# Larger x loads, regrouped PSUM banks at the handover, an earlier key store and another tail, in a hybrid attention block on 8 cores

**Trace summary.** The page is one execution under the profiler, slowest core; times in us unless marked ns, Lnnn a source line. Parts: engine busy times, 40 slices in busy tenths (PEclk is TensorE's granted clock), DMA queues, the critical chain, the costliest instruction groups (busy, mean ns, idle before and its releaser), DMA issues.

```text
span 655.9 us, 15236 instructions; the slowest of 8 cores (647.1 to 655.9 us)
## 1 busy us (share of the span) xinstructions
PE 605.6 (92%) x4858; PEld 590.7 (90%) x4858; DVE 442.3 (67%) x867; ACT 297.9 (45%) x552; POOL 44.6 (7%) x114
## 2 busy tenths in 40 slices
PE   0999899999999999988699999998999999999991
PEld 0799899999999999988699999998999999999990
DVE  1887346655657568656367888568897777777754
ACT  3773023333242332211355768284776555566533
POOL 1000211011031200005000000000000000000000
PEclk9999799999999999989699999999999999999996
DMA  7968564455645542229699972362366565555302
GB/s 204 291 203 201 135 200 141 139 154 172 168 145 176 141 147 62 68 68 241 167 276 286 295 241 82 96 218 66 114 203 226 167 197 180 182 185 181 108 1 64
DMA packets 64277, 108.01 MB, mean 165 GB/s; under 512 B 5928, under 2 KB 44744, under 8 KB 62664
## 3 DMA queue, kind: packets, MB, share of 16 engines
q1 hardware_dynamic: 63624, 105.99, 55.1%
q10 hardware_dynamic: 576, 1.05, 0.8%
HBM read 86.67 MB, written 20.35 MB: 163 GB/s over the span
## 4 chain that ended last, share of the span: by engine, by line
PE 79%; DMA 6%; DVE 4%; ACT 3%; issue 3%; SPq 3%; DVEq 0%; ACTq 0%
PE kv_v L1143 13%; PE mlp_units L151 5%; PE mlp_units L150 5%; PE mlp_units L149 5%; PE kv_k L149 5%; PE kv_k L151 4%; PE kv_k L150 4%; PE mlp_y L150 4%; PE mlp_y L149 4%; PE mlp_y L151 4%; PE fox_o L149 2%; PE fox_o L150 2%; PE fox_o L151 2%; DMA q_parts<-own_out_hl 2%; PE kv_steps L1241 2%
## 5 line engine op out<-in xcount | busy, mean ns | idle before, releaser
L1143 PE MATMUL kv_v<-all_parts,attention_x_parts 128*128 128x256 f32 (+1 forms) x768 | 108.7, 292 | 3.4 <-DVE all_first_parts L1000 2.0
L1143 PEld LDWEIGHTS kv_v<-all_parts,attention_x_parts 128*128 128x128 f32 x768 | 99.6, 193 | 4.1 <-issue 3.7
L1813 ACT ACTIVATE all_parts<-all_raw 128x1024 fp32r<-128x1024 f32 x56 | 59.3, 1063 | 36.1 <-PE mlp_units L151 17.6
L149 PE MATMUL kv_k<-attention_x_parts,all_parts 128*128 128x256 f32 x256 | 75.5, 295 | 0.0
L150 PE MATMUL kv_k<-attention_x_parts,all_parts 128*128 128x256 f32 x256 | 72.1, 282 | 0.0
L151 PE MATMUL kv_k<-attention_x_parts,all_parts 128*128 128x256 f32 x256 | 72.0, 281 | 0.0
L1889 DVE TENSOR_TENSOR all_parts<-all_raw,all_parts 128x1024 fp32r<-128x1024 f32 x56 | 68.4, 1221 | 0.7 <-ACT all_parts L1813 0.6
L1460 ACT ACTIVATE fox_prob<-fox_scores,attention_negF 128x260 f32<-128x260 f32 (+1 forms) x128 | 48.2, 422 | 39.9 <-PE fox_scores L1588 35.1
L1083 DVE SCALAR_TENSOR_TENSOR attention_fox_top<-kv_steps,kv_negF,attention_fox_top 128x260 f32<-128x260 f32 (+1 forms) x112 | 45.4, 407 | 25.2 <-PE kv_steps L1241 20.9
L149 PE MATMUL mlp_units<-mlp_h_hi,all_parts 128*128 128x260 f32 x192 | 54.1, 282 | 0.9 <-DVE mlp_h_lo L1923 0.9
L151 PE MATMUL mlp_units<-mlp_h_hi,all_parts 128*128 128x260 f32 x192 | 54.3, 283 | 0.0
(11 more groups left out here) (289 smaller groups left out, 1715.1 us busy)
## 6 DMA issues: line engine op xcount, KB each, us to landing
all_raw<-w_a SPq DMA_DIRECT2D x22, 512.0 KB, 5.3
all_raw<-w_g SPq DMA_DIRECT2D x22, 512.0 KB, 5.5
all_raw<-w_down SPq DMA_DIRECT2D x22, 512.0 KB, 3.6
v_parts<-all_first_parts SPq DMA_DIRECT2D x32, 256.0 KB, 2.5
all_parts<-k_parts SPq DMA_DIRECT2D x8, 896.0 KB, 7.0
all_raw<-xT SPq DMA_DIRECT2D x6, 1024.0 KB, 6.2
all_raw<-x_rows SPq DMA_DIRECT2D x6, 1024.0 KB, 5.5
all_raw<-w_own SPq DMA_DIRECT2D x8, 512.0 KB, 12.0
```

The costliest lines, as they stand in the source:

```text
L149: nc.tensor.matmul(out, w_hi, x_hi, start=start, stop=False)
L1143: i = nc.tensor.matmul(ps_v[:, e, 0:cols.stop - cols.start], x[:, b % 2, k, t * P:(t + 1) * P], w[:, k, cols], start=first, stop=last)
L1813: nc.scalar.activation(w_hi[n % PARTS], raw[:, n % RAWS], ACT.Copy).then_inc(w_hi_done, 1)
```

**Old kernel.**

| what | us |
|---|---|
| median of 3 runs (lowest to highest) | 658.13 (657.57 to 658.65) |
| the profiled execution's own time | 657.45 |
| span of its slowest core (cores 647.1 to 655.9) | 655.9 |
| TensorE busy | 605.6 (92%) |
| VectorE busy | 442.3 (67%) |
| ScalarE busy | 297.9 (45%) |
| first work of ScalarE on x, after waiting for its load | at 12.06 |
| first product on TensorE | at 16.81 |

**Computes.**

```python
def rmsnorm(x, g):
    inv = lax.rsqrt(jnp.mean(xf * xf, axis=-1, keepdims=True) + EPS)
    return xf * inv * g
...
h = rmsnorm(x, pre_attn_g)
proj = h @ w_in
qa, ka, va, qb, kb, vb, f_logit = jnp.split(proj, SPLITS, axis=-1)
out_a = swa_sink_mixer(qa, ka, va, swa_sinks, rel_bias_table)   # window of 2 chunks of 64, T5 bias, sinks
log_f = jax.nn.log_sigmoid(f_logit + fox_forget_b)
out_b = fox_mixer(qb, kb, vb, log_f)    # softmax(q.k/8 + F[t] - F[s]) over all s <= t, F = cumsum(log_f)
mix = jnp.concatenate([out_a, out_b], axis=-1) @ w_out
x = x + rmsnorm(mix, post_attn_g)
h = rmsnorm(x, pre_ffn_g)
y = conv_ffn(h, w_up, conv_w, conv_b, w_down)   # gelu(a) * g after the convolution
x = x + rmsnorm(y, post_ffn_g)
```

**Change tried.** It makes six edits. The x of each own block is loaded in two loads of 512 KB instead of four of 256 KB, and the squares of a pair come behind the rounding of the next pair; the fourth unit of the own projection gets a fourth bank. All window steps stand four quarters later (`FIRST_QUARTER`). The last value tile is computed in the keys' banks and the last block's keys in the values' banks, and the next stages' bank orders are swapped to match. The last half of the keys is stored before the second loads of the forgetting attention. ScalarE takes the logarithm straight from the sum of squares, with the scale and `EPS` as bias, and VectorE computes the mean afterwards. In the tail a logarithm of one column stands after the last gelu, and the outputs go out as one store for each pair of tiles, issued in turn from two engines. Two additions to `negF` also move a few steps earlier.

```diff
@@ own_programs
+    bank_of = lambda u: shared["ps_v"][:, 1] if u == 3 else ps[:, (u - (u > 3)) % 3]
...
-        for i in range(4):
-            sp.dma_start(x_raw[:, 0, 2 * i:2 * i + 2], dram["xT"][OWN_BLOCKS[0]][:, 2 * i:2 * i + 2]).then_inc(x_in[i], 16)
-            if i % 2 == 0:
-                weights(i // 2)
+        for i in range(2):
+            sp.dma_start(x_raw[:, 0, 4 * i:4 * i + 4], dram["xT"][OWN_BLOCKS[0]][:, 4 * i:4 * i + 4]).then_inc(x_in[i], 16)
+            weights(i)
...
-        for i in range(4):
-            act.dma_start(x_raw[:, 1, 2 * i:2 * i + 2], dram["xT"][OWN_BLOCKS[1]][:, 2 * i:2 * i + 2]).then_inc(x_in[i], 16)
+        for i in range(2):
+            act.dma_start(x_raw[:, 1, 4 * i:4 * i + 4], dram["xT"][OWN_BLOCKS[1]][:, 4 * i:4 * i + 4]).then_inc(x_in[i], 16)
...
             if k % 4 == 0:
                 high(k // 4)
-            x_square(k)
-            x_square(k + 1)
-        for u in ARRIVE[2:4]:
-            high(u)
-        act.wait_ge(mean_done, 1)
-        nc.scalar.activation(inv, mean, ACT.Ln).then_inc(root_done, 1)
+            if k:
+                x_square(k - 2)
+                x_square(k - 1)
+        x_square(KD - 2)
+        x_square(KD - 1)
+        high(2)
+        high(3)
+        act.wait_ge(summed, 1)
+        nc.scalar.activation(inv, ps_sum[:, 0:WIN], ACT.Ln, scale=1.0 / D, bias=c["eps"][:]).then_inc(root_done, 1)
...
-            if u >= 3:
-                pe.wait_ge(scaled, u - 2)
+            if u >= 4:
+                pe.wait_ge(scaled, u - 3 if u < 7 else u - 2)
...
-                if u == 1 and k == 3:
-
+                if u == 1 and k == 4:
                     pe.wait_ge(gathered, KD - 1)
@@ keys_and_values
-    FIRST_QUARTER, HEAD_QUARTERS = 13, 28
+    FIRST_QUARTER, HEAD_QUARTERS = 17, 28
...
+    value_banks = lambda n: ps_k if n == NT - 1 else ps_v
+    key_banks = lambda b: ps_v if b == NB - 1 else ps_k
...
+        store_k(NB - 1, 1)
         fox["second_loads"](sp)
-        store_k(NB - 1, 1)
...
-            if n and k == 0:
+            if n == NT - 1 and k == 0:
+                pe.wait_ge(k_copied, 2 * b)
+            elif n and k == 0:
                 pe.wait_ge(v_lo_done, n)
...
-            if b and j % 2 == 0 and k == 0:
+            if b == NB - 1 and j == k == 0:
+                pe.wait_ge(v_lo_done, NT - 1)
+            elif 0 < b < NB - 1 and j % 2 == 0 and k == 0:
                 pe.wait_ge(k_copied, (b - 1) * 2 + j // 2 + 1)
@@ forgetting_attention
-    BANK = (2, 3, 0, 1, 4)
+    BANK = (0, 1, 2, 3, 4)
@@ the last stage
-    OUT_BANKS = (3, 0, 1, 4, 2, 5, 3, 0)
+    OUT_BANKS = (1, 2, 3, 4, 0, 5, 1, 2)
+    own_cols = lambda tile: tile.rearrange("p k (c n) -> p k c n", c=PARTS_OF_OWN)[:, :, :, HALO:]
...
+    def store(engine, i):
+
+        engine.wait_ge(y_added, i + 1)
+        engine.dma_start(dram["out"][:, 2 * i:2 * i + 2].rearrange("p k (c n) -> p k c n", c=PARTS_OF_OWN),
+                         own_cols(x1[:, 2 * i:2 * i + 2])).then_inc(stored, 16)
...
-        for i in range(KD // 2):
-            sp.wait_ge(y_added, i + 1)
-            for e in range(PARTS_OF_OWN):
-                sp.dma_start(dram["out"][:, 2 * i:2 * i + 2, e * P:(e + 1) * P],
-                             x1[:, 2 * i:2 * i + 2, e * QC + HALO:(e + 1) * QC]).then_inc(stored, 16)
-        sp.wait_ge(stored, 16 * KD)
+        for i in range(0, KD // 2, 2):
+            store(sp, i)
+        sp.wait_ge(stored, 16 * KD // 2)
...
-            act.wait_ge(mean_done, i + 1)
-            nc.scalar.activation(inv[:, i, 0:n], mean[:, i, 0:n], ACT.Ln).then_inc(root_done, 1)
+            act.wait_ge(*((y_summed, 1) if i == 2 else (summed, i + 1)))
+            nc.scalar.activation(inv[:, i, 0:n], ps_sum[:, 0:n], ACT.Ln, scale=1.0 / D, bias=c["eps"][:]).then_inc(root_done, 1)
...
+            if i == NF:
+                nc.scalar.activation(part[:, 0:1], c["ones"][:, 0:1], ACT.Ln)
...
         root(2)
+        for i in range(1, KD // 2, 2):
+            store(act, i)
```

More of the change, by code:

```diff
@@ L236, in own_programs @@
     ps, ps_dist, ps_sum, ps_v = shared["ps_s"], shared["ps_k"][:, 0], shared["ps_k"][:, 1], shared["ps_v"][:, 0]
+    bank_of = lambda u: shared["ps_v"][:, 1] if u == 3 else ps[:, (u - (u > 3)) % 3]
     both = lambda tile, k: tile[:, :, k]
     const_in, gains_in = m.sem("const_in"), m.sem("gains_in")
-    x_in = [m.sem(f"x_in{i}") for i in range(4)]
+    x_in = [m.sem(f"x_in{i}") for i in range(2)]
     w_in = [m.sem(f"w_in{i}") for i in range(SLOTS)]
@@ L344, in x_high @@
         def x_high(k):
-            if k % 2 == 0:
-                act.wait_ge(x_in[k // 2], 32)
+            if k % 4 == 0:
+                act.wait_ge(x_in[k // 4], 32)
             nc.scalar.activation(both(x_hi, k), both(x_raw, k), ACT.Copy, scale=c["gains"][:, k:k + 1]).then_inc(x_hi_done, 1)
@@ L392, in gpsimd @@
     def gpsimd(pool):
+        nc.gpsimd.memset(c["eps"][:], EPS)
         nc.gpsimd.memset(c["ones"][:], 1.0).then_inc(made, 1)
@@ L422, in vector @@
                 unit_low(0)
+            if k > 2:
+                add_square(k - 2)
+            if k:
+                add_square(k - 1)
             if k == KD - 2:
                 unit_low(1)
-            if k:
-                add_square(k)
-            add_square(k + 1)
+        add_square(KD - 2)
+        add_square(KD - 1)
         unit_low(2)
-        dve.wait_ge(summed, 1)
+        dve.wait_ge(root_done, 1)
         nc.vector.tensor_scalar(mean, ps_sum[:, 0:WIN], 1.0 / D, EPS, ALU.mult, ALU.add).then_inc(mean_done, 1)
@@ L438, in evacuate @@
             if UNITS[u] == "v":
-                nc.vector.tensor_tensor(value[:], ps[:, u % 3, 0:n], inv, ALU.mult).then_inc(scaled, 1)
+                nc.vector.tensor_tensor(value[:], bank_of(u)[:, 0:n], inv, ALU.mult).then_inc(scaled, 1)
                 return
@@ L444, in evacuate @@
             if u < 2:
-                nc.vector.tensor_tensor(out[:, u % 2], ps[:, u % 3], inv, ALU.mult).then_inc(scaled, 1)
+                nc.vector.tensor_tensor(out[:, u % 2], bank_of(u), inv, ALU.mult).then_inc(scaled, 1)
             else:
-                nc.vector.tensor_tensor(halves(out[:, u % 2, 0:Q]), halves(ps[:, u % 3, 0:Q]), queries(inv), ALU.mult).then_inc(scaled, 1)
+                nc.vector.tensor_tensor(halves(out[:, u % 2, 0:Q]), halves(bank_of(u)[:, 0:Q]), queries(inv), ALU.mult).then_inc(scaled, 1)
             if u == OUTS:
@@ L499, in unit @@
                 if u < 2:
-                    i = three_passes(nc, halves(ps[:, u % 3], BLK), wh[:, k], wl[:, k], both(x_hi, k), both(x_lo, k), k == 0, k == KD - 1)
+                    i = three_passes(nc, halves(bank_of(u), BLK), wh[:, k], wl[:, k], both(x_hi, k), both(x_lo, k), k == 0, k == KD - 1)
                 else:
-                    i = three_passes(nc, halves(ps[:, u % 3, 0:Q]), wh[:, k], wl[:, k], both(x_hi, k)[:, :, BLK - QC:], both(x_lo, k)[:, :, BLK - QC:],
+                    i = three_passes(nc, halves(bank_of(u)[:, 0:Q]), wh[:, k], wl[:, k], both(x_hi, k)[:, :, BLK - QC:], both(x_lo, k)[:, :, BLK - QC:],
                                      k == 0, k == KD - 1)
@@ L901, in values @@
                 act.wait_ge(v_out[n % 2], n // 2 * 32)
-            nc.scalar.activation(halves_of_values(v_hi[:, n % 2]), ps_v[:, :, 0:VH], ACT.Copy, scale=inv[:, TILES[n]:TILES[n] + 1]).then_inc(v_hi_done, 1)
+            nc.scalar.activation(halves_of_values(v_hi[:, n % 2]), value_banks(n)[:, :, 0:VH], ACT.Copy, scale=inv[:, TILES[n]:TILES[n] + 1]).then_inc(v_hi_done, 1)
         def gates(b):
@@ L980, in keys @@
                 dve.wait_ge(k_lo_done, (b - 1) * 2 + i + 1)
-            nc.vector.tensor_tensor(k_st[:, i], ps_k[:, i].rearrange("p (a n) -> p a n", a=2), spread(inv_bc[:, b % 2], 2),
+            nc.vector.tensor_tensor(k_st[:, i], key_banks(b)[:, i].rearrange("p (a n) -> p a n", a=2), spread(inv_bc[:, b % 2], 2),
                                     ALU.mult).then_inc(k_copied, 1)
@@ L997, in values_low @@
                 dve.wait_ge(side, TURN["F", b - 2, 0] + 1)
-            nc.vector.scalar_tensor_tensor(z[:, b % 2, t], ps_v[:, 1, VH:VH + H], inv[:, TILES[n]:TILES[n] + 1], c["heads"][:, H:2 * H],
+            nc.vector.scalar_tensor_tensor(z[:, b % 2, t], value_banks(n)[:, 1, VH:VH + H], inv[:, TILES[n]:TILES[n] + 1], c["heads"][:, H:2 * H],
                                            ALU.mult, ALU.add).then_inc(z_done, 1)
-            nc.vector.scalar_tensor_tensor(halves_of_values(v_lo[:, n % 2]), ps_v[:, :, 0:VH], inv[:, TILES[n]:TILES[n] + 1],
+            nc.vector.scalar_tensor_tensor(halves_of_values(v_lo[:, n % 2]), value_banks(n)[:, :, 0:VH], inv[:, TILES[n]:TILES[n] + 1],
                                            halves_of_values(v_hi[:, n % 2]).bitcast(F32), ALU.mult, ALU.subtract).then_inc(v_lo_done, 1)
@@ L1119, in vector @@
                 fox["first_shift"](dve)
[L1120 to L1124, removed]
+                dve.wait_ge(sums_done, NT)
```

(13 more changed lines are left out.)

**Predicted.** TensorE, busy for 92% of the span, was taken as the bound. The terms 3.0 + 2.0 + 4.1 + 1.8 + 0.3 = 11.2 us, against about 1.5 us given back, led to 658.1 - 9.7 = 648.4 us, range 643 to 654.5.

**Outcome.** The edit saved 0.79% of the run time.

The changed kernel takes 652.49 us (651.15 to 653.75, 5 runs) against 658.05 us for the kernel before, a ratio of the means of 0.9921 (95% interval 0.9901 to 0.9942): it is 0.8% or about 5.2 us faster (5.6 us by the medians). The forecast was 648.4 us. In some executions of this program, whatever the kernel, the cores of one die show a lower granted clock and the time is some per cent longer; all times and ratios given here are of the other executions.

What follows compares the result with a forecast made beforehand.

Steps and rivals of the forecast that it cites:

- the shift of the window heads by four quarters: First window head: four quarters of projection ahead of the queries' reload should cover TensorE's 3.0 us wait, about 3 us.
- the last keys' store: Last keys: stored first, they land some 5 us earlier, TensorE's 4.1 us wait for maxima goes, loads lose little; about 4 us.
- The value tile: Last value tile: TensorE's 2.0 us wait for the rounding of the tile before goes, as its banks were read long ago.
- The tail: Tail: the 1.28 us table load leaves the chain and the last pair goes out with one store; about 1.8 us.
- The start: Start: fewer, larger x loads and squares moved behind the next pair's rounding; nothing to half a microsecond.
- Given back: Forgetting attention: its loads wait for the later window heads, so the queue order may give back about 1.5 us.

**Why the prediction was right in its direction, with a gain forecast 4.5 us too large.**

The forecast was 9.7 us less than before; the change brought 5.2 us. It holds in its direction and range, not in every step. That the total came out no further off has some luck in it: one edit brought up to 2 us more than its term, and another at least 2.8 us less. In what follows, "keys" is the stage that projects keys and values, with the window heads strewn in, and "forget" the forgetting attention behind it. Stage times and waits are means over the eight cores of a profile.

**The main cause of the gain is the shift of the window heads by four quarters.** Put into the kernel before by itself it made the kernel 0.69% faster (ratio 0.9931, 0.991 to 0.9952, about 4.5 us); taken out of the changed kernel it left the time of before (ratio 0.9997 instead of 0.9921, 5.0 us). The forecast gave it TensorE's wait for the queries' reload, 3.0 us, as if it could be fully covered. The mechanism was right and the size wrong on two sides. The four quarters covered less than the wait: 1.4 us of it was left on the slowest core. And the idle time had a second price: on core 3 the granted clock read 0.69 and 0.62 in the two 5 us windows from the wait on, with 30 products where the next window has 44, and in the changed kernel it read 1.00 in both. When the shift was undone, "keys" grew by 4.2 us: the wait for the reload was about 3 us longer (4.3 instead of 1.3), all waits together 2.5 us, and the half clock was back on all 8 cores. Half of the time that TensorE worked at half clock, an estimate of what it cost, is 2.2 us; 0.5 us less than the sum of the two was seen. The Trainium skill's page "TensorE: Matmul & The Clock Gate", Part 1, lists two states of the clock, 1.2 GHz when TensorE is idle and 2.4 GHz when it is busy; the trace agrees, as every stretch in its clock record stands at 0.5 or at 1.0 of full speed. The clock by itself, with the same wait, was not tried.

**The step that failed is the last keys' store.** Issued ahead of the second loads it was to save the 4.1 us that TensorE waited for VectorE's maxima. That was the wait of the slowest core; the mean was 3.3 us. That wait did go, but alone in the kernel before the edit measured nothing (ratio 1.0001, 0.9986 to 1.0015), and put back behind the loads in the changed kernel it gave 653.03 us, ratio 0.9941 (0.9921 to 0.9961) against the change's 0.9921 (0.9901 to 0.9942): about 1.3 us, with intervals that overlap. The forecast said that the loads behind the store "lose little, since they wait for the first half anyway". In fact the load of the second head's keys went out behind four more issues of about 0.6 us each, took 7.0 to 11.6 us to land where before it had taken 6.1 to 7.7, and TensorE waited for it, 4.8 us as the mean of the cores and 3.9 us on the slowest. One wait was exchanged for another of much the same size. The four cores on which that load took 10.4 us or more had the four longest "forget" stages, 115.9 to 118.7 us; the other four took 111.9 to 114.5. Part of the slow landing comes from the loads issued behind it: held back until it had landed, they let it land in 5.7 to 8.5 us. The time stayed all the same (652.38 us): the wait for these keys fell only to 3.0 us, and two cores, the slowest among them, then waited 3.5 us for values.

**The value tile** was forecast at 2.0 us, the wait that goes. Put back in the old banks it cost 2.8 us in "keys" and 3.2 us by the ratios, of which the wait that came back is 1.6 us. Beside that wait three cores ran at half clock for 3.4 us, by the same estimate 0.6 us as the mean; 1.6 and 0.6 together are about the forecast. Five cores also had a stretch at half clock near the first window head, where the tile has no part; by the estimate it costs 1.1 us. So the term was about right.

**The tail** was forecast at 1.8 us and measured 1.9, 14.5 to 12.6 us on average. From the last sum of squares to the first step after the roots it is 1.4 us shorter, most of which is the table load (1.28 us before); the steps from there to the first scaling (0.3 us) and the scaling with the stores (0.2 us) make up the rest. The Trainium skill's page "ScalarE: Activation LUTs", section "What ACT_TABLE_LOAD costs", gives about 1283 ns for the load, and the trace agrees. It adds about 1380 ns for a drain, 2.66 us in all; here the measurement decides for the smaller price, as the load began and the logarithm followed within 0.02 us of their neighbours, and the path became 1.4 us shorter.

**The start** got 0 to 0.5 us: the first product came at 14.6 instead of 14.9 us and the own stage took 0.3 us longer, together nothing.

**Given back.** The forecast took off 1.5 us because the later window heads would delay the loads of the forgetting attention. The "forget" stage did lengthen, by 1.9 us, but not for that reason: with the heads back in their old place it still took 115.8 us. TensorE's waits in it are 0.7 us longer (8.8 instead of 8.1) and the time at half clock costs by the estimate 0.9 us more; 0.3 us is left. What brings these waits and stretches is open. All five kernels that rest on the changed one have 115.1 to 115.8 us, the three that rest on the kernel before 112.8 to 114.4; neither the store, the window heads nor the value tile's banks, each undone by itself, remove it. One trace of it: a wait of 1.3 us for ScalarE early in the stage is gone in all five, but with the store behind the loads, as before, the wait for the maxima is then 5.8 us where it was 3.3. The new own stage and the earlier additions to `negF` were not tried.

**The sum.** The undone parts add up to about 10 us (5.0, 3.2, 1.9 and nothing for the store), nearly the forecast, but together they bring 5.2; all edits but the shift brought nothing together (ratio 0.9997, 0.9979 to 1.0016). About 2 us of the difference is the longer "forget" stage. Another part may be the reload of the queries, for which TensorE waited 4.3 us with all edits but the shift in place, and 2.8 us in the kernel before. The kernel before with only the store moved, whose own stage is unchanged, showed 3.7 us, so much of this may be what one execution differs from the next; it stays open.

**What to carry to other kernels.**

Price an idle stretch of TensorE by the wait and by the granted clock of the windows behind it; here an edit aimed at 3.0 us of waiting was worth 4.5 to 5.0 us. Where stores and loads share one issue queue, bringing a store forward pushes the loads behind it back, and loads that had waited in the queue for that store now follow at once and stretch the landing of those ahead of them (7.0 to 11.6 us here, 5.7 to 8.5 with them held back): before counting the wait that goes, look for the next consumer of each delayed load. Test each edit alone and undone, since the gains of edits that share a wait or a queue need not add up.

**What the runs showed of the hardware.**

The same load of 896 KB took 7.0 to 7.2 us to land on four cores and 10.4 to 11.6 us on the other four in one execution, with nothing between; before the change all eight took 6.1 to 7.7 us. A load of 128 KB issued 1.6 us before it fell into the same two groups, 2.7 to 2.9 and 5.3 to 5.8 us. Other kernels with the store first also had values between the groups (7.4 to 10.2 us), and why a core falls into one or the other is not shown.

Idle times of 2.0 us or less were enough in some places for a half-clock stretch on some cores and not on others: the wait of 2.0 us for the value tile in the kernel before brought one on three of eight cores, and the one of 1.6 us with its banks put back on three as well. Longer ones did not always bring it: in the kernel before, two cores waited 2.6 and 2.8 us for the reload and kept the full clock.
